# Decoder layer: the attention's products of probabilities and values as three split passes

## What was changed

The values are rounded by ScalarE into `vm_hi` (where the gated branch `ygT` was) and their remainder `vm_lo` is made by VectorE straight from the bank; likewise the transposed probabilities into `probT_hi` and `probT_lo`, the latter in the place of `prob` of the same head. VectorE now drains those banks. The product runs as three passes. As `vm_hi` lies in `memreg`, the first rounding of values waits for `ys_ready`, the two gain loads into `memreg` are issued after the last `pv`, and VectorE waits for them later.

```diff
-        probT = G_hi[:, 2048:4096].rearrange("p (b m t) -> p b m t", b=2, m=MT)
+        probT_hi, probT_lo = (greg_r[:, at_:at_ + 2048].rearrange("p (b m t) -> p b m t", b=2, m=MT) for at_ in (6144, 4096))
...
-        vm = kvreg[:, 2048:4096].rearrange("p (t d) -> p t d", t=MT)
+        vm_hi, vm_lo = (r.rearrange("p (t d) -> p t d", t=MT) for r in (memreg_r[:, :], kvreg_r[:, 2048:4096]))
...
-        jobs("vv", 4, "act")
+        jobs("vv", 4, "dve")
...
-                ORDER.extend(("pT", 2 * (hd - 1) + n, "act") for n in range(2))
+                ORDER.extend(("pT", 2 * (hd - 1) + n, "dve") for n in range(2))
...
-            pool.wait_ge(ys_ready, 4)
+            pool.wait_ge(psum_filled, filled("pv", 2 * HEADS - 1))
             pool.dma_start(gain_ffn, norm_ffn.partition_broadcast(P).rearrange("p a d -> p (a d)")).then_inc(gains_loaded, 16)
             pool.dma_start(gain_fin, norm_final.partition_broadcast(P)).then_inc(gains_loaded, 16)
...
             def v_rows_drained(n):
                 act.wait_ge(psum_filled, filled("vv", n))
-                act.activation(vm[:, n % 2, HALF * (n // 2):HALF * (n // 2 + 1)], bank_of("vv", n)[:, :],
-                               ACT.Copy).then_inc(act_drained, 1)
+                act.activation(vm_hi[:, n % 2, HALF * (n // 2):HALF * (n // 2 + 1)], bank_of("vv", n)[:, :],
+                               ACT.Copy).then_inc(vm_rounded, 1)
...
+            act.wait_ge(ys_ready, 4)
             v_rows_drained(0)
...
-                        act.wait_ge(psum_filled, filled("pT", 2 * hd - 3))
+                        act.wait_ge(psum_filled, filled("pv", 2 * hd - 3))
...
-                        act.activation(probT[:, (hd - 1) % 2, n, :], bank_of("pT", 2 * (hd - 1) + n)[:, :], ACT.Copy).then_inc(act_drained, 1)
+                        act.activation(probT_hi[:, (hd - 1) % 2, n, :], bank_of("pT", 2 * (hd - 1) + n)[:, :], ACT.Copy).then_inc(probT_rounded, 1)
...
+            def v_remainder(n):
+                at_ = (slice(None), n % 2, slice(HALF * (n // 2), HALF * (n // 2 + 1)))
+                dve.wait_ge(vm_rounded, n + 1)
+                lo_of(vm_lo[at_], bank_of("vv", n)[:, :], vm_hi[at_]).then_inc(dve_drained, 1)
+
+            v_remainder(0)
+            v_remainder(1)
             weights_lo("bp")
+            v_remainder(2)
+            v_remainder(3)
...
+            def probs_remainder(hd):
+                dve.wait_ge(psum_filled, filled("pT", 2 * hd + 1))
+                for n in range(2):
+                    dve.wait_ge(probT_rounded, 2 * hd + n + 1)
+                    lo_of(probT_lo[:, hd % 2, n, :], bank_of("pT", 2 * hd + n)[:, :], probT_hi[:, hd % 2, n, :]).then_inc(dve_drained, 1)
+
             for hd in range(HEADS + 1):
+                if hd >= 1:
+                    probs_remainder(hd - 1)
                 if hd < HEADS:
                     maxima(hd)
                     divide(hd)
...
-            dve.wait_ge(gains_loaded, 64)
-
...
                 rstd(rs_z[:, t:t + 1], ss_z[:, t:t + 1])
+                if t == 0:
+                    dve.wait_ge(gains_loaded, 64)
...
-                            ins = mm(b[:, :], vm[:, k, HD * o_ + P * n:HD * o_ + P * (n + 1)], probT[:, o_ % 2, k, :], k == 0, k == MT - 1)
+                            ins = three(b[:, :], (vm_hi, vm_lo), (probT_hi, probT_lo), (slice(None), k, slice(HD * o_ + P * n, HD * o_ + P * (n + 1))),
+                                        (slice(None), o_ % 2, k), k == 0, k == MT - 1)
```

More of the change, by code:

```diff
@@ L251, in bass_hybrid_decoder_layer @@
         neg_max, prob_ready = sem("neg_max"), sem("prob_ready")
+        vm_rounded, probT_rounded = sem("vm_rounded"), sem("probT_rounded")
         gains_loaded, z_squared, z_normed, z_stored = sem("gains_loaded"), sem("z_squared"), sem("z_normed"), sem("z_stored")
```

## The computation

```python
q = (hn @ w_q).reshape(b, s, X_HEADS, X_HEAD_DIM)
kv = memn @ w_kv
k = kv[..., :D_MODEL].reshape(b, m, X_HEADS, X_HEAD_DIM)
v = kv[..., D_MODEL:].reshape(b, m, X_HEADS, X_HEAD_DIM)
scores = jnp.einsum('bshd,bmhd->bhsm', q, k) * (X_HEAD_DIM ** -0.5)
p = jax.nn.softmax(scores, axis=-1).astype(v.dtype)
o = jnp.einsum('bhsm,bmhd->bshd', p, v).reshape(b, s, D_MODEL)
return o @ w_o
```

## Where the time went without the edit

| what | value |
|---|---|
| time, median of 3 (lowest to highest) | 822.75 us (820.80 to 824.08) |
| the profiled execution: time, span | 821.2 us, 819.2 us |
| mean granted TensorE clock | 0.981 |
| busy: TensorE, its weight loads | 776.7 us (95%), 610.9 us (75%) |
| busy: VectorE, ScalarE, GpSimd | 605.9 us (74%), 430.9 us (53%), 96.9 us (12%) |
| the chain of waits, by engine | PE 92%, DVE 4%, DMA 2%, ACT 1%, issue 1% |
| the two loads of gains into memreg, issue to landing | 13.4 to 14.1 us, issued at 304.5 and 305.1 us |

### Its profile

The page is one execution under the profiler, slowest core; times in us unless marked ns, Lnnn a source line. Parts: engine busy times, 40 slices in busy tenths (PEclk is TensorE's granted clock), DMA queues, the critical chain, the costliest instruction groups (busy, mean ns, idle before and its releaser), DMA issues.

```text
span 819.2 us, 9846 instructions
## 1 busy us (share of the span) xinstructions
PE 776.7 (95%) x3922; PEld 610.9 (75%) x3922; DVE 605.9 (74%) x829; ACT 430.9 (53%) x477; POOL 96.9 (12%) x153
## 2 busy tenths in 40 slices
PE   2999999999999999989999987999999999999994
PEld 2588987889988888868767877777777777777763
DVE  5899999964465494461456457999999899998967
ACT  5654634223375221253444122778788787778842
POOL 5000010010000000000010000108201010100460
PEclk9999999999999999999999986999999999999998
DMA  9604135944885425222030384899999999999982
GB/s 251 212 10 176 50 114 142 127 158 168 296 308 207 166 76 218 103 103 103 1 104 0 138 305 174 285 397 347 329 378 389 393 400 402 404 400 408 369 155 103
DMA packets 44702, 181.66 MB, mean 222 GB/s; under 512 B 8496, under 2 KB 12656, under 8 KB 38192
## 3 DMA queue, kind: packets, MB, share of 16 engines
q1 hardware_dynamic: 36496, 155.46, 52.9%
q0 software_dynamic: 6560, 20.44, 9.0%
q10 hardware_dynamic: 1600, 5.13, 1.6%
HBM read 167.00 MB, written 17.95 MB: 226 GB/s over the span
## 4 chain that ended last, share of the span: by engine, by line
PE 92%; DVE 4%; DMA 2%; ACT 1%; issue 1%; SPq 0%; DVEq 0%
PE bank L1736 87%; PE bank L1739 5%; DMA slot<-in_w_in_dram 2%; DVE areg L1078 1%; DVE slot_r L1078 1%; DVE areg_r L1078 0%; DVE hreg L1078 0%; ACT greg_r L904 0%; ACT ureg L943 0%; SPq L452 0%; DVE slot L1082 0%; DVE greg_r L1078 0%; ACT greg L897 0%; DVE slot L1078 0%; ACT greg L914 0%
## 5 line engine op out<-in xcount | busy, mean ns | idle before, releaser
L1736 PE MATMUL bank<-slot_r 128*128 128x512 f32 (+1 forms) x672 | 206.4, 371 | 0.0
L1736 PE MATMUL bank<-slot_r,greg_r 128*96 128x512 f32 (+1 forms) x416 | 153.0, 393 | 0.0
L1736 PEld LDWEIGHTS bank<-slot_r 128*128 128x128 f32 x672 | 122.1, 188 | 22.2 <-issue 0.6
L1078 DVE TENSOR_TENSOR slot_r<-slot,kvreg_r 128x2048 fp32r<-128x2048 f32 x48 | 109.4, 2285 | 14.7 <-ACT kvreg_r L934 14.3
L1078 DVE TENSOR_TENSOR slot_r<-slot,ureg_r 128x2048 fp32r<-128x2048 f32 x48 | 109.3, 2284 | 8.2 <-ACT ureg_r L934 7.6
L934 ACT ACTIVATE kvreg_r<-slot 128x2048 fp32r<-128x2048 f32 x48 | 91.8, 1915 | 19.9 <-PE bank L1736 19.9
L934 ACT ACTIVATE ureg_r<-slot 128x2048 fp32r<-128x2048 f32 x48 | 91.9, 1915 | 16.9 <-PE bank L1736 16.9
L1736 PEld LDWEIGHTS bank<-slot_r,greg_r 128*96 128x96 f32 (+1 forms) x416 | 71.3, 172 | 23.6 <-issue 0.5
L1078 DVE TENSOR_TENSOR slot_r<-slot,slot_r 128x2048 fp32r<-128x2048 f32 x35 | 78.6, 2286 | 12.4 <-ACT slot_r L739 9.8
L1736 PE MATMUL bank<-ureg_r,greg_r 128*96 128x512 f32 x256 | 83.4, 396 | 0.0
L1736 PE MATMUL bank<-kvreg_r,greg_r 128*96 128x512 f32 x256 | 83.3, 396 | 0.0
(11 more groups left out here) (281 smaller groups left out, 1228.7 us busy)
## 6 DMA issues: line engine op xcount, KB each, us to landing
slot<-in_exp_w_dram SPq DMA_DIRECT2D x48, 2048.0 KB, 18.4
slot<-in_w_in_dram SPq DMA_DIRECT2D x6, 2048.0 KB, 8.9
slot<-in_x_wkv_dram SPq DMA_DIRECT2D x4, 2048.0 KB, 10.9
y_d<-greg ACTq DMA_DIRECT2D x13, 384.0 KB, 9.7
gate_d<-greg POOLq DMA_DIRECT2D x16, 256.0 KB, 3.5
greg<-gate_d SPq DMA_DIRECT2D x2, 2048.0 KB, 7.4
slot<-in_w_out_dram SPq DMA_DIRECT2D x2, 2048.0 KB, 12.4
slot<-in_x_wq_dram SPq DMA_DIRECT2D x2, 2048.0 KB, 10.3
```

The source lines that it names most:

```text
L1078: return V.tensor_tensor(out=o_, in0=a, in1=b, op=op)
L1736: return nc.tensor.matmul(o_, lhsT=l_, rhs=r_, start=first, stop=last)
```

## Expected

TensorE, busy for nearly all of the attention stage, was taken as the bound, through when it gets its operands. Heads 0 and 1 (-1.5 us), head 2 (nothing) and head 3 (+1.9) summed to +0.4 us: 823.2 us, range 820.8 to 827.3.

## Timing with the edit

Run time stayed within half a per cent, up by 0.42%.

The kernel with the change took 825.6 us (median of 14 executions, 820.98 to 828.81), the kernel before 821.89 us beside it (median of 14). The ratio is 1.0042, 95% interval 1.0025 to 1.0059: 3.5 us slower (2 to 5), which is clear of noise and under half a per cent.

A forecast was written before the change was run, and what follows sets the result against it.

The forecast's parts named there:

- within 0.5%: Whole kernel: the time stays within 0.5% of the kernel before, given chance 0.78.
- The sum: Attention heads: -1.5 us from heads 0 and 1, nothing from head 2, +1.9 us from head 3, together +0.4 us.
- three passes are cheaper than one plain float32 product: Products of values with probabilities: 8 instructions in 3.60 us become twelve passes in 2.72 us, about 0.74 us less per head.
- head 2 nothing: Head 2 keeps no saving, as head 3's transposes already wait for VectorE's division (0.46 us), a chain beginning at the scores.
- the wait of head 3: Head 3's products wait for VectorE's remainders, queued behind four of outputs: start 2.6 us later, 0.74 shorter, +1.9 us.
- the rival: Head 3: granted clock falls after TensorE's wait, products at half rate some 4 us, 827 us; slower by over 0.5%: 0.17.
- the gains: Gain loads issued near 434, 13.8 us under way, land by about 448 to 450, before first use near 452; stays hidden.

## Review

### Why the prediction was right, and which term it mis-sized

The forecast was 823.2 us with a range of 820.8 to 827.3, "within 0.5%" the likeliest; 825.6 us lies in the range, at +0.42%. The sum was +0.4 us, and 3.5 us came (ratio 1.0042): the range was wide enough, while the sum missed most of the loss.

**Main cause.** The slowdown comes from the last head. There no scores stand between the transposes of the probabilities and their products with the values, and the new remainders of the probabilities queue on VectorE behind four remainders of outputs (2.49 us). TensorE stands for 3.71 us, and its granted clock falls from 1.00 to 0.50. In the traces this head costs 3.7 us, of which 1.6 are the clock's; the shorter products of the heads before it give 1.6 us back, and a longer stay at half clock at the router takes another 1.5 us, whose cause is open. The experiments bear out the part of the last head. With only a wait of that length added to the kernel before, it took 826.45 against 821.08 us. With the change kept and the wait filled with 14 passes of work, so that the clock stayed at 1.00, it took 822.62 us, 1.7 us over the kernel before beside it; with the four remainders of outputs moved behind those of the probabilities, 822.36 us, 1.4 us over it.

**Right: three passes are cheaper than one plain float32 product.** The forecast gave heads 0 and 1 together 1.5 us and head 2 nothing. Heads 0 and 1 shrank by 0.71 us each, from the start of one head's transposes to the next, and head 2 by 0.2 us. Head 2 kept so little because the weight loads of head 3's transposes still waited for VectorE's division, 0.73 us after and 0.46 us before.

**Right: the wait of head 3.** The forecast had VectorE reach the remainders of the probabilities at 429.33 us, end them at 430.6, and the products start then, 2.6 us later than before. Against the start of the transposes they start 2.8 us later (4.80 us behind it instead of 1.99). That the trace has almost the same clock times, 429.32 and 430.66 us, is luck: the forecast had not moved them by the 1.5 us that heads 0 and 1 save, and this trace reached the attention 1.5 us later.

**Mis-sized: head 3's clock was left out of the sum.** Twelve passes were counted at 0.227 us, and the fall of the clock was only the rival, put at 827 us for some 4 us of products at half rate. It happened: five passes from 430.66 to 432.76 us took 0.42 us each. From head 3's transposes to the router it cost 3.7 us (52.6 to 56.3) where +1.9 was summed. With the wait filled it cost 2.1 us, so the remaining 1.6 us are the clock's, for 3.4 us at half. The rival had the right mechanism and twice its price: 4 us at half rate lose about 2 us, which with the forecast's own sum makes 825 and not 827. The Trainium skill, page "TensorE: Matmul & The Clock Gate", Part 1, says "the default state is throttled, and activity releases the throttle". The windows of the kernel with the change agree: the granted clock is 1.00 before the gap, 0.50 behind it and 1.00 again from 434.3 us on.

**Missed: the fall at the router.** The sum let everything behind the attention move as a whole. In the trace of the change the clock fell 3.4 instead of 6.0 us behind the first router group and stayed at half for 23.9 instead of 20.4 us. The stretch from this group to the experts' first products took 31.6 instead of 30.0 us. The stretches add up: -1.6 + 3.7 + 1.5 = +3.6 us. The kernel with the outputs' remainders moved has the same 23.9 and 31.7 us; the four others have 20.4 or 20.5 and 30.0 us. The median times at half clock of all executions fit, though they come in steps of 1.6 us: 37.9 us in the change, of which 3.4 lie at head 3 (430.9 to 434.3 by the windows), leaves 34.5; the kernel with the outputs' remainders moved has 34.5; the kernel before and those with the wait filled and with the gains and the draining moved alone have 31.1 to 31.2; the one with the wait alone has 34.6, less 3.4 at head 3. Why two kernels stay longer at half clock at the router and the others do not is not settled. It is 1.6 us of why moving the remainders did not make the kernel 1 to 2 us faster than before, as had been expected; the rest of that miss is open.

**Right in effect, wrong in size: the gains.** They were forecast to be under way for 13.8 us, as before, and landed 4.6 us after their issue at 435.5, far ahead of their first use at 455.8 us. With the products as before, and only the gains issued and waited for later and the first draining of values behind the gated branch, the kernel took 821.38 us against 821.08, which is the same.

The 1.5 us by which the change's trace is late before the attention (transposes of head 0 at 387.74 against 386.26) are not shown to be the change's: most of them come up when ScalarE's rounding of the `glu` weights starts, 219.73 against 218.27 us, behind the load of these weights and ahead of every changed instruction. The other kernels have 386.9 to 387.5 us at head 0, also the one whose only edit lies behind it.

### What to carry to other kernels

Price a new operand step at the place where nothing else stands between its producer and its consumer: in a pipelined loop that is the last turn, and there count what already queues on the engine that gets the step. If TensorE is to stand there for several microseconds, work out the sum with the fall of the clock as well: here a gap of 3.7 us dropped it and one of 2.0 us did not, and the fall raised the price of the last head from 2.1 to 3.7 us. A gap that can't be closed by reordering can be filled with work, which here left the kernel 1.7 us over the one before, against 1.4 us with the gap shortened.

### What the runs showed of the hardware

- A wait of 3.6 to 3.7 us of TensorE behind 1 us of transposes was followed by a granted clock of 0.50 for 3.4 us; in the kernel with a wait of 2.0 us in the same place the clock stayed at 1.00. Filler passes whose result is thrown away (14 of 512 columns in 3.46 us) kept it at 1.00 as well.
- The place of a fall against the work can differ between kernels that run the same instructions: at the router it came 3.4 to 6.0 us behind the start of the same group in six traces. In the two with 3.4 and 3.8 us the clock stayed at half for 23.9 us, in the four with 5.0 to 6.0 us for 20.4 or 20.5 us, and the stretch to the experts took 1.5 to 1.6 us longer in the two.
- The time at half clock goes with the spread between executions of one kernel: of 14 executions of the change, the one with 29.5 us took 820.98 us and the one with 46.3 us took 828.38 us.
- Two loads of 512 KB took 13.4 to 14.1 us to land when issued right behind two loads of 2 MB (`x` and query weights) and 3.7 to 4.6 us, over four kernels, when issued with no other load before them.
